# The expert layer of a hybrid decoder: a dense pass for samples and three prompt tiles in place of a gather

## The chip, the cores and the metric

The program runs on one NeuronCore of a Trainium2 chip. Its engines are TensorE (PE: matmuls into PSUM), VectorE (DVE), ScalarE (ACT), GpSimd (POOL) and SyncE (SP, which only issues DMAs); each runs its own list of instructions and they meet through semaphores. The metric is the device time of one execution in microseconds (us). The kernel before takes 1924.22 us, the median of 3 runs (1920.98 to 1928.87).

## The reference, cut to what matters

One layer of a decoder for 512 prompt tokens and 32 sample tokens (8 sequences of 4), all in 4-byte floats. A state-space mixer, two attentions and an output projection come first; the part that changes is the expert layer, a product-key mixture with 16384 experts of width 1024:

```python
q = (xc @ wq).reshape(c, 8, 2, 128)                 # 8 heads, two half queries
s1 = einsum('chd,kd->chk', q[:, :, 0], k1)          # 128 scores for the first key
s2 = einsum('chd,kd->chk', q[:, :, 1], k2)          # 128 for the second
v1, i1 = top_k(s1, 16); v2, i2 = top_k(s2, 16)
sc, ci = top_k(v1[..., :, None] + v2[..., None, :], 16)     # best 16 pairs of 256
expert = ia * 128 + ib                              # keys of the winning pairs
gate = softmax(sc)
a = einsum('chkd,cd->chk', u_tab[expert], xc)       # 128 experts a token
y = einsum('chk,chkd->cd', gate * gelu(a), v_tab[expert])
```

So each token uses 8 x 16 = 128 of 16384 experts; each of the two tables holds 16384 rows of 4 KB, 67 MB.

## The kernel before

The tokens stand in five tiles: four of 128 prompt tokens and one of 32 samples. The stages before the expert layer (projections, attentions, state-space blend, gate of the mixer) are not touched; the last of them ends at about 342 us. `experts` (L1042) then handles the tiles in the order samples, prompt tiles 0 to 3.

*Gathering.* The samples' experts are spread over four groups of 32 partitions, so they take 32 steps, a prompt tile takes 128: 544 steps in all. A step gathers one row of `peer_u` for each of the 128 partitions by an indirect DMA of GpSimd (`L1180`, 512 KB) into one of `RU = 7` slots, and, `LAG = 34` steps later, one row of `peer_v` (`L1189`) into one of `RV = 8`. VectorE forms the dot of the U row with the token's normed row (`L1346`), ScalarE a GELU per group of 16 steps and a diagonal matrix of the weights (`L1422`), and TensorE multiplies this diagonal with the V rows, two matmuls of 512 columns, summing in PSUM (`L1540`).

*Routing.* `route(k, b)` works out two heads of tile k, quarter b, on VectorE (`best`, `sums`, `numbers`, L1215 to 1285): two passes of eight maxima for 128 scores, the candidate pairs, their best 16, and the keys behind them by one-hot multiplications. `gates(k, b)` divides the exponentials that ScalarE made (`exps`). The list `due` puts these pieces, and the query matmuls that feed them (L1465 to L1503), at fixed steps of the gather loop, a tile ahead of their use.

*Order.* Each engine's list is written out by hand as the loops stand; nothing reorders it. GpSimd waits for a free slot (`s_dot`, `s_mm`) before each gather.

Of the kernel before, what the change touches and what calls it, by code (L numbers as in the profile page):

```python
# [19 lines left out]
AX = mybir.AxisListType  # L20
# [4 lines left out]
P = 128  # L25
# [22 lines left out]
SLOTS = PH * TOPK  # L48

# [909 lines left out]
def gate(nc, d, K):  # L959

    with Stage(nc, "gate") as S:
# [13 lines left out]
        with S.block() as block:  # L975
            @block.sync
            def _(sp):
# [7 lines left out]
                sp.dma_start(K.ident4[:, :], d["ident4"]).then_inc(K.s_small, 16)  # L985
                sp.dma_start(K.x[:, 0:4, :], d["x_tok"][0:SEQ, :].rearrange("(i p) n -> p i n", p=P)).then_inc(K.s_x, 16)
# [55 lines left out]
def experts(nc, d, K):  # L1042

    with Stage(nc, "peer") as S:  # L1050
# [27 lines left out]
        xnT = S.sb("xnT", [P, KD, P])  # L1080
# [638 lines left out]
```

## Time and profile before

| | |
|---|---|
| median of the timed runs | 1924.22 us |
| profiled execution: span | 1932.6 us (8.4 us over that median) |
| end of TensorE's last matmul, start of the last addition | 1928.38 us |
| TensorE, VectorE, ScalarE, GpSimd busy | 1477.8, 1073.3, 372.7, 1271.4 us |
| gathered by GpSimd's queue | 571.18 MB in 156928 packets |
| granted TensorE clock, mean | 0.937 of 2.4 GHz |

The profiled execution's span is the only time of that execution that the profile gives; the text sets its sums against this span. A matmul record in the trace shows start and duration; durations overlap in a stream, so the cost of one is read from the distance between starts or from a run of many. In the list by form a shape like `128x512 f32` is partitions by elements. A line of kernel.py (L1540) names where an instruction was written; what stands behind `<-` is read, what stands before is written. "Idle before, releaser" says for how long an engine had nothing to do and what ended it.

### The profile page before, as it was taken

To read this page: it belongs to the slowest core of one execution; us is meant where nothing else is said; L and a number is where in the kernel's file an instruction comes from. 1 tells how busy PE (TensorE), PEld (TensorE's weight loads), DVE (VectorE), ACT (ScalarE), POOL (GpSimd) and SP (SyncE) were. 2 spreads that over 40 slices of the span, in tenths; PEclk is the share of its full clock that TensorE was granted. 3 is DMA by queue.
4 is the path that set the end of the run, shared out by engine and by line. 5 is a ranking of instruction groups with operands and counts; after the bars stand their busy time and mean duration, and the time that the engine had idled before them with its cause. 6 is when DMAs were issued, how large, how long until landed. Compare 5 with 4: busy or idle time off the path is not lost.

```text
span 1932.6 us, 14654 instructions
## 1 busy us (share of the span) xinstructions
PE 1477.8 (76%) x4385; PEld 627.3 (32%) x4385; DVE 1073.3 (56%) x2669; ACT 372.7 (19%) x891; POOL 1271.4 (66%) x1303
## 2 busy tenths in 40 slices
PE   7096478697959977777997776789867777777789
PEld 3055256242314422222442222234322222222233
DVE  4932441486785884445499444447964444444430
ACT  1023223102212211111221111112211111111111
POOL 2902820067777677777777777777777777777773
PEclk9598668899989989999998999999999999999999
DMA  7004407179999899999999999999999999999996
GB/s 304 16 24 89 139 26 319 39 247 321 342 351 381 301 346 402 410 408 409 410 336 346 361 374 372 404 410 362 347 353 374 388 410 408 409 409 409 409 402 231
DMA packets 171053, 618.32 MB, mean 320 GB/s; under 512 B 19728, under 2 KB 25184, under 8 KB 169984
## 3 DMA queue, kind: packets, MB, share of 16 engines
q0 software_dynamic: 156928, 571.18, 77.3%
q1 hardware_dynamic: 14048, 46.22, 7.0%
q8 instruction: 36, 0.59, 0.1%
q14 instruction: 41, 0.34, 0.0%
HBM read 610.52 MB, written 5.19 MB: 319 GB/s over the span
## 4 chain that ended last, share of the span: by engine, by line
PE 24%; DMA 19%; POOL 16%; DVE 15%; issue 7%; ACT 1%; DVEq 0%; ACTq 0%
PE sb_peer_acc L1540 19%; DMA sb_kept_V<-peer_v,sb_kept_expert 17%; POOL sb_peer_U L1180 9%; POOL sb_kept_V L1189 7%; DVE sb_peer_U L1346 4%; PE sb_peer_pq L1465 4%; DMA sb_peer_U<-peer_u,sb_kept_expert 1%; DVE sb_peer_hot L1281 1%; DVE sb_peer_f L1284 1%; DVE sb_peer_idx L1233 1%; DVE sb_peer_idx L1225 1%; DVE sb_peer_left L1226 1%; DVE sb_peer_val L1230 1%; DMA sb_peer_U<-peer_u,sb_peer_es 1%; DVE sb_peer_hot L1283 1%
## 5 line engine op out<-in xcount | busy, mean ns | idle before, releaser
L1540 PE MATMUL sb_peer_acc<-sb_kept_V,sb_peer_dg 128*128 128x512 f32 (+1 forms) x2176 | 1051.9, 619 | 311.7 <-DMA sb_kept_V<-peer_v,sb_kept_expert 205.1
L1346 DVE CUSTOM_DVE_ANT_0 sb_peer_U<-sb_peer_U,sb_rows_xn 128x1024 f32<-128x1024 f32 x512 | 619.6, 1223 | 546.4 <-DMA sb_peer_U<-peer_u,sb_kept_expert 536.7
L1540 PEld LDWEIGHTS sb_peer_acc<-sb_kept_V,sb_peer_dg 128*128 128x128 f32 (+1 forms) x2176 | 380.9, 189 | 958.5 <-issue 504.2
L1189 POOL DMA_INDIRECT sb_kept_V<-peer_v,sb_kept_expert x512 | 550.2, 1075 | 168.8 <-issue 93.5
L1180 POOL DMA_INDIRECT sb_peer_U<-peer_u,sb_kept_expert x512 | 522.2, 1020 | 185.0 <-issue 151.1
L1422 ACT ACTIVATE sb_peer_dg<-sb_kept_ident,sb_peer_wt 128x128 f32<-128x128 f32 (+1 forms) x544 | 210.6, 395 | 1069.8 <-PE sb_peer_acc L1540 841.4
L1180 POOL DMA_INDIRECT sb_peer_U<-peer_u,sb_peer_es x32 | 43.0, 1344 | 142.5 <-DVE sb_peer_es L1285 122.2
L1465 PE MATMUL sb_peer_pq<-sb_rows_wq,sb_peer_xnT 128*128 128x512 f32 x256 | 114.2, 599 | 1.1 <-ACT sb_peer_xnT L1374 1.1
L459 PE MATMUL sb_proj_pz<-sb_proj_w_in,sb_proj_xT 128*128 128x512 f32 (+1 forms) x192 | 73.4, 544 | 8.1 <-DVE sb_proj_xT L317 8.1
L1465 PEld LDWEIGHTS sb_peer_pq<-sb_rows_wq,sb_peer_xnT 128*128 128x128 f32 x256 | 49.0, 192 | 63.8 <-issue 62.3
L459 PEld LDWEIGHTS sb_proj_pz<-sb_proj_w_in,sb_proj_xT 128*128 128x128 f32 x192 | 37.9, 200 | 42.7 <-issue 41.1
L622 POOL MEMSET sb_rows_wq<- 16x4096 f32 x1 | 3.5, 3504 | 68.2 <-POOLq L163 68.2
L436 PE MATMUL sb_proj_pt<-sb_kept_ident,sb_proj_zn 128*128 128x128 f32 (+1 forms) x29 | 4.8, 296 | 55.8 <-DVE sb_proj_zn L425 52.6
L1346 DVE DVE_READ_ACCUMULATOR2_ANT sb_peer_a<- 128x1 f32 x544 | 44.4, 82 | 0.0
L1346 DVE CUSTOM_DVE_ANT_0 sb_peer_U<-sb_peer_U,sb_peer_xs 128x1024 f32<-128x1024 f32 x32 | 38.2, 1222 | 7.1 <-DMA sb_peer_U<-peer_u,sb_peer_es 7.0
L1189 POOL DMA_INDIRECT sb_kept_V<-peer_v,sb_peer_es x32 | 35.7, 1116 | 9.7 <-issue 9.1
L691 PE MATMUL sb_blend_pp<-sb_kept_ident,sb_rows_wq 128*128 128x128 f32 x60 | 12.8, 381 | 37.6 <-DVE sb_rows_wq L853 37.6
L632 POOL TENSOR_TENSOR sb_blend_prod<-sb_tables_A,sb_tables_W 128x64 f32<-128x64 f32 x64 | 25.4, 397 | 18.9 <-ACT sb_y_wg L941 14.0
L225 POOL TENSOR_TENSOR sb_tables_W<-sb_tables_Lrev,sb_tables_bb 128x2048 f32<-128x2048 f32 x2 | 7.7, 3872 | 37.2 <-DVE sb_tables_A L389 37.1
L1369 ACT ACTIVATE sb_peer_rowq<-sb_peer_pq 128x512 f32<-128x512 f32 x17 | 10.1, 593 | 105.3 <-PE sb_peer_pq L1465 95.5
L1035 DVE TENSOR_TENSOR sb_rows_xn<-sb_gate_yT,sb_gate_sg 128x64 f32<-128x64 f32 x32 | 5.4, 270 | 43.2 <-ACT sb_gate_sg L1022 43.2
L393 DVE TENSOR_SCALAR sb_proj_memT<-sb_proj_memT,sb_proj_g 128x256 f32<-128x256 f32 x8 | 29.4, 3740 | 0.0
(259 smaller groups left out, 1079.3 us busy)
## 6 DMA issues: line engine op xcount, KB each, us to landing
sb_peer_U<-peer_u,sb_kept_expert POOLq DMA_INDIRECT x512, 6.6
sb_kept_V<-peer_v,sb_kept_expert POOLq DMA_INDIRECT x512, 6.6
sb_proj_w_in<-w_in SPq DMA_DIRECT2D x8, 640.0 KB, 10.7
sb_kept_V<-w_out SPq DMA_DIRECT2D x1, 4096.0 KB, 13.3
sb_proj_xT<-xT SPq DMA_DIRECT2D x8, 272.0 KB, 9.6
sb_proj_x<-x_tok SPq DMA_DIRECT2D x4, 512.0 KB, 12.4
sb_proj_w_mem<-w_mem SPq DMA_DIRECT2D x1, 2048.0 KB, 19.7
sb_blend_MT<-sb_rows_wq SPq DMA_DIRECT2D x8, 256.0 KB, 10.0
```

The costliest lines, as they stand in the source:

```text
L393: dve.tensor_scalar(memT[:, k, :], memT[:, k, :], g1[:, 1, k:k + 1], None, ALU.mult).then_inc(s_gain, 1)
L459: mm = pe.matmul(pz[j % 2][:r, c:c + w], xT[:, k, j * P:j * P + r], w_in[:, k, c:c + w], start=(k == 0), stop=(k == KD - 1))
L632: pool.tensor_tensor(prod[:, :, :, :], A8[:, :, :, :], widen(SPv[:, :, :, j], 1, 2), ALU.mult).then_inc(s_g, 1)
L1180: pool.indirect_dma_start(U[:, n % RU, :], None, d["peer_u"], bass.IndirectOffsetOnAxis(ap=rows(n), axis=0)).then_inc(s_u[n % RU], 16)
L1189: pool.indirect_dma_start(V[:, m % RV, :], None, d["peer_v"], bass.IndirectOffsetOnAxis(ap=rows(m), axis=0)).then_inc(s_v[m % RV], 16)
L1225: dve.max_index(idx[:r, m, 0:8], val[:r, m, 0:8], sc[m])
L1226: ins = dve.match_replace(left[:r, m, :], val[:r, m, 0:8], sc[m], -BIG)
L1230: ins = dve.max(val[:r, m, 8:16], left[:r, m, :])
L1346: dve.tensor_tensor_reduce(U[:, n % RU, :], U[:, n % RU, :], x, 1.0, 0.0, ALU.mult, ALU.add, a[:, g % 2, n % GRP:n % GRP + 1]).then_inc(s_ ...
L1422: act.activation(dst, src, ACT.Copy, scale=wt[:, g % 2, n % GRP:n % GRP + 1]).then_inc(s_dg, 1)
L1465: mm = pe.matmul(pq[:r, 0, :], xnT[:, c, 0:r], K.wq[:, c, 4 * b * P:4 * (b + 1) * P], start=(c == 0), stop=(c == KD - 1))
L1540: mm = pe.matmul(acc[:r, c, :], dg[:, n % RD, 0:r], V[:, n % RV, c * 512:(c + 1) * 512], start=(s == 0), stop=(s == count[k] - 1))
```

## The change

The samples and prompt tiles 0, 1 and 2 (416 tokens, `DT`) no longer gather. A dense loop goes over all experts in 128 blocks of 128 (`PK`): a block's U rows, stored transposed in a new input `peer_uT`, are the stationary operand of 8 matmuls with the 416 transposed tokens as moving operand (`activations`); ScalarE applies the GELU to the 128x416 result, VectorE multiplies it with the gates of this block, and the product is the stationary operand of the matmuls with the block's V rows (`values`), summed in seven PSUM banks over all blocks. SyncE loads U and V blocks three deep.

The gates must stand as a dense matrix experts x tokens. For each token VectorE builds a 128x128 matrix (`hotA`): row = slot, one at the first key, times the gate; GpSimd builds the like for the second key (`hotB`); TensorE multiplies the two (`spread`), four tokens in a batch, 104 batches. ScalarE copies them to SBUF, and SyncE stores them to `g_scratch` in DRAM (13 chunks) and reads them back for 8 blocks at a time. The loop starts when all 104 batches are spread.

Before that, all five projections come first, then the queries of the samples with tiles 0 and 1 (`group(0)`) and of tiles 2 and 3 (`group(1)`), with the weights stationary and 288 and 256 tokens moving. Scores are kept in SBUF. VectorE routes tile 0 and the samples; then four routes of tile 1, each followed by one-hot rows of eight batches; four of tile 2, each followed by ten; then 32 batches.

Tile 3 is still gathered: its routing is cut into seven pieces a quarter, one piece a block of the dense loop; dots (from block 10) and row additions (from block 27) follow at five per four blocks, and its V rows are now added on VectorE instead of TensorE.

The diff, cut to its core:

```diff
-                for n in range(NS):
...
-                    for c in range(2):
-                        mm = pe.matmul(acc[:r, c, :], dg[:, n % RD, 0:r], V[:, n % RV, c * 512:(c + 1) * 512],
-                                       start=(s == 0), stop=(s == count[k] - 1))
-                    mm.then_inc(s_mm, 1)
...
+                def u_block(i):
+                    if i >= 3:
+                        sp.wait_ge(s_um, i - 2)
+                    sp.dma_start(Ut[:, i % 3, :, :], d["peer_uT"][i, :, :, :]).then_inc(s_ut[i % 3], 16)
+
+                def v_block(i):
+                    if i >= 3:
+                        sp.wait_ge(s_vm, i - 2)
+                    sp.dma_start(Vt[:, i % 3, :], d["peer_v"][i * PK:(i + 1) * PK, :]).then_inc(s_vt[i % 3], 16)
...
+                for i in range(3):
+                    u_block(i)
+                    v_block(i)
+
+                for n in range(NB // 8):
+                    k, c = batches[8 * n]
+                    sp.wait_ge(s_ge, 8 * (n + 1))
+                    sp.dma_start(d["g_scratch"][:, :, c:c + NSMP, :].rearrange("g p t e -> p g t e"),
+                                 stg[:, n % 2, :, :, :]).then_inc(s_st[n % 2], 16)
+                for i in range(2):
+                    sp.wait_ge(s_st[i], 16 * ((NB // 8 + 1 - i) // 2))
+                gates_in(0)
+                gates_in(1)
+                for i in range(3, PK):
+                    u_block(i)
+                    if i % GI == 3 and i >= GI:
+                        if i // GI + 1 < NGR:
+                            gates_in(i // GI + 1)
+                    v_block(i)
...
+                for n, (k, c) in enumerate(batches):
+                    if n == bounds[k][0]:
+                        pool.wait_ge(s_kt, turns.index(k) + 1)
+                    if n >= 4:
+                        pool.wait_ge(s_gm, n - 3)
...
+                    for t in range(4):
+                        ins = pool.tensor_scalar(hotB[:, n % 4, t, :], iotaf[:, :], kT[:, 1, c + t:c + t + 1], None, ALU.is_equal)
+                    ins.then_inc(s_B, 1)
...
+                def first_hot(n):
...
+                    if n >= 4:
+                        dve.wait_ge(s_gm, n - 3)
...
+                    for t in range(4):
+                        ins = ts(hotA[:, n % 4, t, :], iotaf[:, :], kT[:, 0, c + t:c + t + 1], kT[:, 2, c + t:c + t + 1],
+                                 ALU.is_equal, ALU.mult)
+                    ins.then_inc(s_A, 1)
...
+                for b in range(4):
+                    route(T0, b)
+                route(S0, 0)
+                slots(T0)
+                slots(S0)
+                for b in range(4):
+                    route(T1, b)
+                    for n in bounds[T0][8 * b:8 * b + 8]:
+                        first_hot(n)
+                slots(T1)
+                for b in range(4):
+                    route(T2, b)
+                    for n in (bounds[S0] + bounds[T1])[10 * b:10 * b + 10]:
+                        first_hot(n)
+                slots(T2)
+                for n in bounds[T2]:
+                    first_hot(n)
...
+                for i in range(PK + 4):
+                    if i < PK:
...
+                        tt(gl[:, i % 3, :], gl[:, i % 3, :], Gr[:, g % 2, :, i % GI], ALU.mult).then_inc(s_w, 1)
+                    if i < 4 * PIECES:
+                        piece(T3, i // PIECES, i % PIECES)
...
+                    for n in paced(i, DOT0):
+                        dot(n)
+                    for m in paced(i, ADD0):
...
+                        add_row(m)
...
+                group_out(0)
+                turned_out(3)
+                turned_out(4)
+                group_out(1)
+                for b in range(4):
+                    exps(T0, b)
+                exps(S0, 0)
...
+                def activations(i):
+                    pe.wait_ge(s_ut[i % 3], 16 * (i // 3 + 1))
+                    if i:
+                        pe.wait_ge(s_gl, i)
+                    else:
+                        pe.wait_ge(s_ge, NB)
                     for c in range(KD):
+                        mm = pe.matmul(pp[:, 7, 0:DT], Ut[:, i % 3, c, :], xT[:, c, 0:DT], start=(c == 0), stop=(c == KD - 1))
+                    mm.then_inc(s_um, 1)
+
+                def values(i):
+                    first, final = i == 0, i == PK - 1
+                    pe.wait_ge(s_w, i + 1)
+                    pe.wait_ge(s_vt[i % 3], 16 * (i // 3 + 1))
+                    for j in range(3):
+                        c = COL[j]
                         for e in range(2):
+                            pe.matmul(pp[:, 2 * j + e, :], gl[:, i % 3, c:c + P], Vt[:, i % 3, e * 512:(e + 1) * 512],
+                                      start=first, stop=final)
                     for q in range(4):
+                        mm = pe.matmul(pp[q * NSMP:(q + 1) * NSMP, 6, 0:D // 4], gl[:, i % 3, COL[4]:COL[4] + NSMP],
+                                       Vt[:, i % 3, q * D // 4:(q + 1) * D // 4], start=first, stop=final)
+                    mm.then_inc(s_vm, 1)
+
+                activations(0)
+                for i in range(PK):
+                    if i + 1 < PK:
+                        activations(i + 1)
+                    values(i)
```

The order of the instructions, at the places that matter. TensorE at the start of the expert stage, before (`psc` holds scores, `pq` queries and turned rows, `acc` the sums; `dg` are the diagonals; `x8` counts written matmuls):

```order
L1510 MATMUL sb_peer_acc<-sb_kept_V,sb_rows_xn 32x256 x32
L1433 MATMUL sb_peer_pq<-sb_kept_ident,sb_rows_xn 128x32 x8
L1444 MATMUL sb_peer_pq<-sb_rows_wq,sb_peer_xnT 32x512 x32
L1449 MATMUL sb_peer_pq<-sb_kept_ident,sb_peer_rowq 128x128 x4
L1454 MATMUL sb_peer_psc<-sb_kept_keys,sb_peer_qT 32x128 x16
L1489 MATMUL sb_peer_acc<-sb_kept_V,sb_rows_xn 128x512 x16
L1433 MATMUL sb_peer_pq<-sb_kept_ident,sb_rows_xn 128x128 x8
L1465 MATMUL sb_peer_pq<-sb_rows_wq,sb_peer_xnT 128x512 x8
```

The same place after (one PSUM tile `pp` for all):

```order
L1626 MATMUL sb_peer_pp<-sb_kept_wo,sb_rows_xn 32x256 x32
L1630 MATMUL sb_peer_pp<-sb_kept_wo,sb_rows_xn 128x512 x64
L1643 MATMUL sb_peer_pp<-sb_kept_ident,sb_rows_xn 128x32 x8
L1643 MATMUL sb_peer_pp<-sb_kept_ident,sb_rows_xn 128x128 x16
L1652 MATMUL sb_peer_pp<-sb_peer_xT,sb_rows_wq 128x288 x48
L1667 MATMUL sb_peer_pp<-sb_kept_keys,sb_peer_qT 128x128 x8
L1673 MATMUL sb_peer_pp<-sb_kept_keys,sb_peer_qT 32x128 x4
```

Before, the first tile's scores and its gathers are under way while three projections are still to come; after, all 64 projection matmuls of the prompt stand ahead of the first query.

TensorE in the change, where the routing ends and the dense loop begins (`sb_rows_wq` is the room of the query weights, which by then holds the one-hot rows and the weighted activations):

```order
L1695 MATMUL sb_peer_pp<-sb_kept_ident,sb_peer_tab 128x128 x3
L1704 MATMUL sb_peer_pp<-sb_rows_wq 128x128 x128
L1738 MATMUL sb_peer_pp<-sb_peer_xT,sb_peer_Ut 128x416 x16
L1748 MATMUL sb_peer_pp<-sb_peer_Vt,sb_rows_wq 128x512 x6
L1751 MATMUL sb_peer_pp<-sb_peer_Vt,sb_rows_wq 32x256 x4
L1738 MATMUL sb_peer_pp<-sb_peer_xT,sb_peer_Ut 128x416 x8
L1748 MATMUL sb_peer_pp<-sb_peer_Vt,sb_rows_wq 128x512 x6
```

The spread of the third tile's 32 batches, 128 matmuls, stands whole ahead of the loop, and then activations of block i+1 come ahead of the values of block i.

VectorE in the change, between two routes of tile 1 (`hot` are the small one-hot rows inside a route, `tab` the table of keys, `sb_rows_wq<-sb_kept_iota,sb_peer_qT` the new 128x128 rows, whose keys lie in the room of `qT`):

```order
L1353 TENSOR_TENSOR sb_peer_hot<-sb_peer_rcb,sb_peer_iota 128x512
L1355 TENSOR_TENSOR sb_peer_hot<-sb_peer_hot,sb_peer_idxb 128x512
L1356 TENSOR_REDUCE sb_peer_tab<-sb_peer_hot 128x32
L1416 TENSOR_SCALAR sb_rows_wq<-sb_kept_iota,sb_peer_qT 128x128 x32
L1288 MAX sb_peer_val<-sb_kept_wo 128x8 x4
```

Where before a route was followed by dots of the gather loop, it is now followed by 32 or 40 one-hot instructions, while GpSimd's list holds 416 of the same form in a row.

## Rows read from the trace of the kernel before

**Rows 1.** The page's 40 slices, DMA row (tenths of mean share).

```profile
DMA  7004407179999899999999999999999999999996
```

**Rows 2.** Two stretches: us, busy (x) by engine, PEclk, DMA, GB/s.

```profile
1644.00:1868.00 224.00, 170.07 (x349) 58.93 (x349) 108.27 (x182) 35.03 (x94) 170.72 (x175) 1.00 1.03 409
1868.00:1928.00 60.00, 59.98 (x140) 26.50 (x140) 0.17 (x1) 12.92 (x33) 27.09 (x29) 1.00 0.76 282
```

**Rows 3.** Chain of waits in order: start us, us, what.

```profile
927.42 6.87 PE sb_peer_pq L1465 x16
...
1859.98 7.90 DMA sb_kept_V<-peer_v,sb_kept_expert
1868.02 60.34 PE sb_peer_acc L1540 x140
1928.38 1.22 DVE sb_kept_x L1316
```

**Rows 4.** ScalarE in order of time, gate stage: start us, us, what.

```profile
330.88 0.50 ACT L1022 ACTIVATE sb_gate_sg<-sb_gate_pq,sb_gate_bg 128x288 f32<-128x288 f32 x1 [1.44 <-PE sb_gate_pq L1005]
332.82 0.50 ACT L1022 ACTIVATE sb_gate_sg<-sb_gate_pq,sb_gate_bg 128x288 f32<-128x288 f32 x1 [1.44 <-PE sb_gate_pq L1005]
```

**Rows 5.** TensorE in order of time, start of the expert stage.

```profile
342.12 3.66 PE L1510 MATMUL sb_peer_acc<-sb_kept_V,sb_rows_xn 128*32 128x256 f32 x64 [1.57 <-PEq L975]
...
386.65 1.97 PE L1433 MATMUL sb_peer_pq<-sb_kept_ident,sb_rows_xn 128*128 128x128 f32 x8 [6.57 <-DVE sb_rows_xn L1212]
...
400.34 1.16 PE L1503 MATMUL sb_peer_psc<-sb_kept_keys,sb_peer_qT 128*128 128x128 f32 x8 [0.69 <-ACT sb_peer_qT L1380]
401.33 13.90 PE L1489 MATMUL sb_peer_acc<-sb_kept_V,sb_rows_xn 128*128 128x512 f32 x32
```

**Rows 6.** VectorE in order of time, one route: first and last.

```profile
366.29 0.89 DVE L1222 MAX8 sb_peer_val<-sb_peer_psc 128x8 f32<-128x128 f32 x4 [14.39 <-PE sb_peer_psc L1454]
...
380.45 0.19 DVE L1285 SCALAR_TENSOR_TENSOR sb_peer_es<-sb_peer_f 128x32 uint32<-128x32 f32 x1
```

**Rows 7.** GpSimd in order of time, 168 to 188 us.

```profile
168.90 0.39 POOL L625 COPY sb_tables_W<-sb_tables_s 128x256 f32<-128x256 f32 x1 [2.58 <-PE sb_blend_pp L743]
169.24 0.15 POOL L626 MEMSET sb_tables_W<- 128x32 f32 x1
...
187.01 0.35 POOL L632 TENSOR_TENSOR sb_blend_prod<-sb_tables_A,sb_tables_W 128x64 f32<-128x64 f32 x1
187.43 0.25 POOL L635 TENSOR_TENSOR sb_blend_part<-sb_blend_prod 128x32 f32<-128x32 f32 x1
```

**Rows 8.** VectorE and GpSimd in order of time, up to 97 us.

```profile
10.38 0.50 DVE L317 TENSOR_SCALAR sb_proj_xT<-sb_proj_xT,sb_proj_g 128x544 f32<-128x544 f32 x1 [2.46 <-DMA sb_proj_w_in<-w_in]
...
53.13 16.81 DVE L393 TENSOR_SCALAR sb_proj_memT<-sb_proj_memT,sb_proj_g 128x256 f32<-128x256 f32 x4
...
69.93 4.84 DVE L411 TENSOR_TENSOR sb_proj_sq<-sb_proj_z 128x640 f32<-128x640 f32 x1
...
95.73 0.80 DVE L411 TENSOR_TENSOR sb_proj_sq<-sb_proj_z 128x640 f32<-128x640 f32 x1
...
56.95 3.89 POOL L226 TENSOR_TENSOR sb_proj_tmp<-sb_tables_Lrev,sb_tables_bb 128x2048 f32<-128x2048 f32 x1
...
89.43 5.23 POOL L237 TENSOR_TENSOR sb_tables_Q<-sb_tables_Q,sb_proj_tmp 128x2304 f32<-128x2304 f32 x1
```

**Rows 9.** ScalarE by form: xcount, busy us, mean ns, idle before.

```profile
L1380 ACT ACTIVATE sb_peer_qT<-sb_peer_pq 128x512 f32<-128x512 f32 x17 | 10.2, 597 | 30.6 <-PE sb_peer_pq L1475 29.8 <-PE sb_peer_pq L1449 0.7
```

**Rows 10.** DMA issues: xcount, KB each, median us to landing.

```profile
sb_peer_U<-peer_u,sb_kept_expert POOLq DMA_INDIRECT x512, 6.6
...
sb_proj_x<-x_tok SPq DMA_DIRECT2D x4, 512.0 KB, 12.4
sb_proj_w_mem<-w_mem SPq DMA_DIRECT2D x1, 2048.0 KB, 19.7
```

**Rows 11.** VectorE by form from 340 us: count, busy, mean ns.

```profile
L1212 DVE SCALAR_TENSOR_TENSOR sb_rows_xn<-sb_kept_x,sb_peer_ss,sb_kept_g 128x1024 f32<-128x1024 f32 x4 | 5.1, 1285 | 0.1
```

More of the change, by code:

```diff
@@ new lines, in _ @@
+                add_out(0)
+                add_out(1)
+                rows(0)
+                add_out(2)
+                rows(1)
+                add_out(3)
+                rows(2)
+                add_out(4)
+                rows(3)
+                rows(4)
+                step(dve.tensor_copy(iota[:, :], iotaf[:, 0:TOPK]))
+                for b in range(4):
[7 more added lines that the diff above has]
+                        first_hot(n)
@@ L1493, in scores @@
-                def scores(k, b):
-                    r = ROWS[order[k]]
-                    pe.wait_ge(s_qe, part(k, b) + 1)
-                    if k == 1:
-                        pe.wait_ge(s_h, NT if b == 1 else NT - 1 if b else 1)
-                    else:
-                        pe.wait_ge(s_sr, part(k - 1, b) + 1)
-                    for m in range(4):
-                        hh = b * 4 + m
-                        mm = pe.matmul(psc[:r, b, m * P:(m + 1) * P], qT[:, hh, 0:r], keys[:, hh % 2, :], start=True, stop=True)
-                    mm.then_inc(s_sc, 1)
@@ new lines, in group, with slots @@
+                def group(g):
+                    for m in range(18):
+                        if m < 16:
+                            queries(g, m)
+                        if m % 4 == 1 and m > 4:
+                            scores(g, (m - 2) // 4)
+                def slots(k):
+                    n = turns.index(k)
+                    pe.wait_ge(s_tab, n + 1)
+                    if n:
+                        pe.wait_ge(s_kt, n)
+                    for e in range(3):
+                        if k == S0:
+                            mm = pe.matmul(pp[:, 4, e * NSMP:(e + 1) * NSMP], tabM[:, e, :, :].rearrange("p q j -> p (q j)"),
+                                           ident4[:, :], start=True, stop=True)
+                        else:
+                            mm = pe.transpose(pp[:, 4, e * P:(e + 1) * P], tab[:, k % 2, e, :], K.ident[:, :])
+                    mm.then_inc(s_tm, 1)
@@ new lines, in spread @@
+                def spread(n):
+                    pe.wait_ge(s_A, n + 1)
+                    pe.wait_ge(s_B, n + 1)
+                    if n >= 3:
+                        pe.wait_ge(s_ge, n - 2)
+                    for t in range(4):
+                        mm = pe.matmul(pp[:, 5 + n % 3, t * PK:(t + 1) * PK], hotB[:, n % 4, t, :], hotA[:, n % 4, t, :],
+                                       start=True, stop=True)
+                    mm.then_inc(s_gm, 1)
+                pe.wait_ge(K.s_wo, 16)
@@ new lines, in _ @@
+                for k in range(NT):
+                    project(k)
+                for k in (S0, T0, T1):
+                    turn(k)
+                pe.wait_ge(s_xe, 3)
+                pe.wait_ge(K.s_wq, 16)
+                group(0)
+                turn(T2)
+                turn(T3)
+                pe.wait_ge(s_xe, 5)
+                group(1)
+                slots(T0)
+                slots(S0)
+                for n in bounds[T0]:
+                    spread(n)
+                slots(T1)
```

697 lines of the change are left out of this document (390 added, 307 removed).

## The prediction

> **What bounds the kernel now.** I read the 40-slice picture first, then two stretches, then the chain of waits. The picture [rows 1] shows the DMA row at 9, once at 8, from the tenth slice nearly to the end. The stretches tell what TensorE does meanwhile: between 1644 and 1868 us it is busy 170 of 224 us at full clock (granted 1.00, the 2.4 GHz level), while the DMA engines stand at 1.03 and move 409 GB/s [rows 2]. The chain says the same: there a matmul step follows each time on a gathered transfer of 7.9 us [rows 3]. So the expert layer before is bound by gathered bytes: 544 steps of 1.05 MB are 571 MB, 1395 us at 409 GB/s, in the 1546 us from 386 us to the end.
>
> The question is what the dense pass costs on TensorE. Its price comes from rows in which TensorE waits for nothing: 16 records of a 128x512 matmul take 6.87 us, and the last 140 take 60.34 us [rows 3]: 0.4294 us a record, and the long run at granted clock 1.00 [rows 2] costs the same. Each written matmul leaves two records (L1489 shows 32 for 16 in the order [rows 5]), so it costs 0.859 us. The 128x288 matmuls of the gate stage leave TensorE eight records per 1.94 us, ScalarE waiting for each [rows 4]: 0.2425 us. The line through both gives 0.3493 us at 416 columns and 0.216 us at 256.
>
> The Trainium skill, TensorE: Matmul & The Clock Gate, section Back-to-back issue gap, gives N/2.4 + 2.5 ns at full clock, 216 ns at 512 columns, without a word on 4-byte operands. The row is twice that; by the rule the sum would be the fifth case below.
>
> **The change part by part.** All times stand on the profiled execution, whose span is 1932.6 us, 8.4 us above the median of the timed runs, 1924.22; I take the 8.4 off at the end. Up to 342.12 us TensorE's order is the same in both kernels.
>
> (1) All five output projections now come first: 3.66 us for the samples, then 13.8 us each for four tiles (32 records; one alone shows 13.90) [rows 5]: done at 401.
>
> (2) Three tiles are turned, 1.97 us each [rows 5], with copies and the last norm between. Estimate 9 us: 410.
>
> (3) First query group: 128 matmuls, 256 records at 0.2425 us, 62.1 us, and four rounds of scores, two tiles at 1.16 us each [rows 5] and a little for the samples, 2.6 us a round: 483. Two more turns, 8 us, then 256 records at 0.216 us, 55.3 us, and four rounds at 2.3 us: 555.
>
> (4) VectorE's routing. One route is 14.3 us, from the first maximum at 366.29 to the last instruction at 380.45 [rows 6]. The first scores are there from about 435 us, so five routes are done at about 514. Then VectorE must wait: ScalarE's exponentials are queued behind its copies of the second query group, which ends at 555. After the gates of five parts it is 560. Nothing covers these 43 us. Eight more routes lie ahead of the dense pass: 114.4 us. Two sets of gates with the turning of their tables: 6.9 us, an estimate.
>
> (5) One-hot rows. VectorE builds 416 and GpSimd 416, each 128x128, in bursts after the routes. VectorE's price is 0.2 us each when queued (four 128-element maxima in 0.89 us [rows 6]). GpSimd shows no such instruction: below it lies a 128x32 memset of 0.15 us, beside it a copy of 256 elements at 0.39 and an addition of 64 at 0.35 us; additions of 32 and 64 elements (0.25 and 0.35 us) extended to 128 give 0.55 us as upper end [rows 7]. I take 0.35, from the 64-element row, the nearest in kind.
>
> Whether the two engines run side by side decides more than these prices. From 53 us VectorE runs four TENSOR_SCALARs of 128x256 in 16.81 us beside GpSimd additions of about 4 us; each takes as long as one GpSimd instruction, though one of 128x544 takes 0.50 us while GpSimd is idle. L411 takes 4.84 us beside GpSimd and 0.80 us once GpSimd has ended at 94.7 [rows 8]. The one-hot rows have the same form (a 4-byte tensor with a scalar per partition) against GpSimd instructions that read and write SBUF. So a pair costs the sum, 0.2 + 0.35 = 0.55 us: 416 pairs are 228.8 us on the path. Side by side, the bursts between routes would cost VectorE 288 x 0.2 = 57.6 us and the last one GpSimd 128 x 0.35 = 44.8 us, together 102 us. I take 229 by the rows just named and keep 102 as the other end. With GpSimd at 0.55 us the sum is 312 us, at 0.15 us it is 146 us.
>
> The Trainium skill, SBUF — State Buffer, section Who interferes with whom, says that a VectorE instruction in a two-port mode and a GpSimd instruction exclude each other for the whole instruction. The rows from 53 us on agree; by the rule the term is 229 us, without it 102.
>
> Under the 2.2 us of a batch of four tokens lie its spread matmuls (8 records of 128x128, near the 1.16 us of the scores) and ScalarE's copy of 512 elements, 0.6 us [rows 9]. The last batch is spread at 560 + 114 + 7 + 229 = 910.
>
> (6) Gates through DRAM. The last of 13 chunks (2 MB) is written, and the first group of gate rows (1.7 MB) read, before the first weights. Loads among others landed after 12.4 us (0.5 MB) and 19.7 us (2 MB) [rows 10]; at 409 GB/s each needs about 5 us plus a start. I take 22 us for both, bounds 12 and 33; two blocks of activations, 11.2 us, run beneath. Values of block 0 start at 932.
>
> (7) The dense loop, 128 blocks. Per block: 8 matmuls of 416 columns, 16 x 0.3493 = 5.59 us; 6 of 512, 12 x 0.4294 = 5.15 us; four sample quarters, which ran 64 records in 3.66 us [rows 5], so 8 take 0.46 us. Sum 11.20, in all 1433 us, less the 11.2 already done: 932 + 1422 = 2354. Beside it lie a GELU and a gate multiplication of 416 elements (about 0.5 us each, needed 11 us after the activations); 1.25 dots and 1.25 row additions on VectorE, both priced by a three-operand pass of 1.29 us [rows 11], at most 9.6 us with a routing piece; and the loads. A block's loads are issued 22 and 28 us ahead of use and land in some 12 us, gathered rows in 6.6 [rows 10]. Bytes fall from 571 MB to 134 dense, 134 gathered and 55 of gates. I cost all this at nothing; a load that lands later than 22 us would stop TensorE once per block.
>
> (8) Tail: four additions of 1.2 us, four of 0.4, and the 3.0 us that now follow the last addition (1928.38 + 1.22 against 1932.6 [rows 3]): 9.5 us. The fourth tile's additions end before this.
>
> Sum: 2354 + 9.5 = 2363.5 us of profiled span; less 8.4, **2355 us**. The loop alone, 1433 us, exceeds the 1395 us of bytes that go, and routing, which lay under the gathers, stands ahead of the loop for 350 us (560 to 910).
>
> **The rivals.**
> Second case: no exclusion in the bursts. 229 becomes 102: 2228 us. For it: these instructions are short, and the gaps between GpSimd's could let VectorE in. Against: rows 8.
> Third case: GpSimd at 0.55 us or more, with exclusion: 416 x 0.2 = 83 us more, 2438.
> Fourth case: TensorE waits in the loop for loads or gate products, say 14 us a block: 128 x 2.8 = 358 us more, 2713. For it: two loads and 2.5 gathered row sets per block share the queues. Against: 22 us of lead against 12.4.
> Fifth case, the other side: the two records of a matmul overlap in a long stream, so that each costs half its spacing, 0.215 us at 512 columns and 0.175 at 416. A block is 2.79 + 2.58 + 0.23 = 5.60 us, the loop 717, the total 2355 - 716 = 1639, faster than before. It decides from 7.8 us a block downward, since (2355 - 1924)/128 = 3.4. For it: no row here. Against: 140 records in a row at 0.431 us. The Trainium skill's gap, named above, comes to about this case.
>
> **How the numbers follow.** First case 0.62, second 0.20, third 0.10, fourth 0.05, fifth 0.03. The prediction is the first, 2355 us, its own range 2270 to 2440 (GpSimd at 0.15 or 0.55 us). With the second case and some 13 us for steps 2 and 6 below it the range is 2215 to 2440; the fourth, the fifth and part of the third lie outside. About 0.5% is what a measurement of this kernel can tell from no change. Slower by over 0.5%: 0.96; within: 0.01; faster: 0.03.
>
> **What would show it.** In the changed profile: 128 periods of 11.2 us with TensorE near 100% at granted clock 1.0 (5.6 is the fifth case, 14 the fourth); bursts of 17 to 22 us on VectorE, 0.55 us an instruction (6 to 8 us and 0.2 is the second case); a VectorE wait of some 40 us ending near 557; the first value matmul near 932; DMA share well under 0.7 in the loop. I am wrong in kind if the period is under 8 us or the loop starts before 700 us.

## The result and the profile after

The changed kernel takes 2345.94 us, the median of 4 runs (2345.33 to 2346.12); the kernel before takes 1926.55 us in the runs beside it. The ratio is 1.215, 95% interval 1.210 to 1.221: slower, by 419 us. The forecast was 2355 us. It is 9 us off, but by luck in part: three errors of 60, 41 and 10 us went in different directions, and one step behind the forecast, the exclusion, was wrong.

The DMA row of the page after, in tenths, answers to [rows 1]: the queues no longer fill.

```profile
DMA  6025080000322342444556656656566566565442
```

The stretches after answer to [rows 2]. Columns: us; busy (count) of PE, weight loads, VectorE, ScalarE, GpSimd; granted clock, DMA share, GB/s.

```profile
485.00:560.00 75.00, 66.59 (x342) 58.65 (x343) 31.50 (x165) 15.81 (x34) 0.67 (x2) 0.97 0.00 1
574.00:780.00 206.00, 101.06 (x583) 93.17 (x583) 193.14 (x812) 45.45 (x81) 170.54 (x277) 0.69 0.26 86
780.00:855.00 75.00, 54.53 (x256) 47.45 (x256) 36.10 (x119) 19.11 (x32) 72.34 (x124) 0.68 0.31 102
872.00:2330.00 1458.00, 1458.00 (x4559) 683.16 (x4560) 471.50 (x815) 77.19 (x146) 306.14 (x256) 1.00 0.56 199
```

Three stages with three limits: up to 780 us VectorE is busy 193 of 206 us (routes and bursts of one-hot rows), then GpSimd 72 of 75 us, and from 872 us on TensorE without a gap at granted clock 1.00, while the DMA engines move 199 GB/s.

TensorE in order of time (start us, us, ..., idle before), start of the expert stage [rows 5] and entry into the dense loop:

```profile
342.76 3.66 PE L1626 MATMUL sb_peer_pp<-sb_kept_wo,sb_rows_xn 128*32 128x256 f32 x64 [1.57 <-PEq L978]
346.35 55.20 PE L1630 MATMUL sb_peer_pp<-sb_kept_wo,sb_rows_xn 128*128 128x512 f32 x128
...
489.95 2.21 PE L1652 MATMUL sb_peer_pp<-sb_peer_xT,sb_rows_wq 128*128 128x256 f32 x9 [1.11 <-ACT sb_peer_xT L1520]
...
855.16 7.91 PE L1738 MATMUL sb_peer_pp<-sb_peer_xT,sb_peer_Ut 128*128 128x416 f32 x16 [0.78 <-ACT sb_rows_wq L1565]
863.78 5.83 PE L1738 MATMUL sb_peer_pp<-sb_peer_xT,sb_peer_Ut 128*128 128x416 f32 x16 [0.70 <-ACT sb_rows_wq L1603]
871.88 7.11 PE L1748 MATMUL sb_peer_pp<-sb_peer_Vt,sb_rows_wq 128*128 128x512 f32 x12 [2.28 <-DVE sb_rows_wq L1484]
```

VectorE: the end of its wait for the exponentials, the first and the fifth burst (a route lies before each), and the start of the last tile's rows, with GpSimd's beside them in the fence after:

```profile
555.57 0.18 DVE L1393 TENSOR_REDUCE sb_peer_dn<-sb_peer_ex 128x2 f32<-128x32 f32 x1 [41.54 <-ACT sb_peer_ex L1553]
...
573.72 9.57 DVE L1416 TENSOR_SCALAR sb_rows_wq<-sb_kept_iota,sb_peer_qT 128x128 f32<-128x128 f32 x32
...
674.24 12.14 DVE L1416 TENSOR_SCALAR sb_rows_wq<-sb_kept_iota,sb_peer_qT 128x128 f32<-128x128 f32 x40
...
777.83 5.34 DVE L1416 TENSOR_SCALAR sb_rows_wq<-sb_kept_iota,sb_peer_qT 128x128 f32<-128x128 f32 x18
```

```profile
777.36 18.79 POOL L1230 TENSOR_SCALAR sb_rows_wq<-sb_kept_iota,sb_peer_qT 128x128 f32<-128x128 f32 x32 [3.41 <-ACT sb_peer_qT L1558]
```

VectorE pays 0.30 us an instruction in all three places, GpSimd 18.79 / 32 = 0.59. In the first burst GpSimd stands still until 577.05 us, so it shows both prices of VectorE's rows (columns: us, busy (count), granted clock, DMA share, GB/s):

```profile
573.70:577.00 3.30, 3.28 (x13) 0.50 0.00 0
577.10:583.00 5.90, 5.90 (x20) 0.80 0.01 3
```

That is 0.25 us alone and 0.295 us beside GpSimd: dearer by a sixth, not by GpSimd's whole instruction.

The loop in steady state on TensorE, one block and the next start:

```profile
1500.67 5.85 PE L1738 MATMUL sb_peer_pp<-sb_peer_xT,sb_peer_Ut 128*128 128x416 f32 x16
1506.36 5.31 PE L1748 MATMUL sb_peer_pp<-sb_peer_Vt,sb_rows_wq 128*128 128x512 f32 x12
1511.61 0.64 PE L1751 MATMUL sb_peer_pp<-sb_peer_Vt,sb_rows_wq 128*32 128x256 f32 x8
1512.17 5.85 PE L1738 MATMUL sb_peer_pp<-sb_peer_xT,sb_peer_Ut 128*128 128x416 f32 x16
```

A block takes 1512.17 - 1500.67 = 11.50 us, the forecast said 11.20. Single records start 0.35 us apart at 416 columns and 0.43 us at 512, as the line through [rows 3, 4] gave; the excess stands at the sample quarters and at the change to them: the last record of 512 columns starts at 1511.08 us and the first quarter at 1511.61, 0.53 us apart instead of 0.43. The chain at the entry (start us, us, what) shows the trip of the gates through DRAM, 7.47 + 8.29 us:

```profile
855.04 7.47 DMA g_scratch<-sb_rows_wq
...
862.53 8.29 DMA sb_rows_wq<-g_scratch
...
870.92 0.92 DVE sb_rows_wq L1484
...
871.88 7.11 PE sb_peer_pp L1748 x12
```

### The profile page after: what moved, and what is told of

Its sections match the earlier page's. It is cut to its first block, busy times and chain, and to the rows that moved or that the text cites. A ratio compares the mean times of both kernels' runs of the same rounds, so it can differ in the third digit from the quotient of the medians.

```text
span 2344.2 us, 20766 instructions
## 1 busy us (share of the span) xinstructions
PE 2062.0 (88%) x7788; PEld 1122.0 (48%) x7788; DVE 957.3 (41%) x2474; ACT 270.0 (12%) x553; POOL 679.3 (29%) x887
## 4 chain that ended last, share of the span: by engine, by line
PE 74%; DVE 10%; issue 1%; DMA 1%; ACT 0%; DVEq 0%
PE sb_peer_pp L1738 31%; PE sb_peer_pp L1748 28%; PE sb_peer_pp L1652 5%; DVE sb_rows_wq L1416 4%; PE sb_peer_pp L1751 3%; PE sb_peer_pp L1704 3%; PE sb_peer_pp L1630 2%; PE sb_peer_pp L1667 1%; DVE sb_peer_hot L1353 0%; DVE sb_peer_tab L1356 0%; DVE sb_peer_idx L1300 0%; DVE sb_peer_idx L1291 0%; DVE sb_peer_left L1292 0%; DMA sb_rows_wq<-g_scratch 0%; DMA g_scratch<-sb_rows_wq 0%
## 5 line engine op out<-in xcount | busy, mean ns | idle before, releaser
L1738 PE MATMUL sb_peer_pp<-sb_peer_xT,sb_peer_Ut 128*128 128x416 f32 x2048 | 751.3, 520 | 1.5 <-ACT sb_rows_wq L1565 0.8
L1748 PE MATMUL sb_peer_pp<-sb_peer_Vt,sb_rows_wq 128*128 128x512 f32 x1536 | 682.0, 593 | 2.3 <-DVE sb_rows_wq L1484 2.3
L1738 PEld LDWEIGHTS sb_peer_pp<-sb_peer_xT,sb_peer_Ut 128*128 128x128 f32 x2048 | 379.5, 190 | 340.7 <-issue 340.7
L1748 PEld LDWEIGHTS sb_peer_pp<-sb_peer_Vt,sb_rows_wq 128*128 128x128 f32 x1536 | 292.3, 190 | 350.7 <-issue 347.8
L1243 POOL DMA_INDIRECT sb_rows_wq<-peer_u,sb_peer_expert x128 | 166.9, 1304 | 778.3 <-DVE sb_peer_a L1454 680.1
L1230 POOL TENSOR_SCALAR sb_rows_wq<-sb_kept_iota,sb_peer_qT 128x128 f32<-128x128 f32 x416 | 252.2, 628 | 338.1 <-ACT sb_peer_qT L1558 300.7
L1704 PE MATMUL sb_peer_pp<-sb_rows_wq 128*128 128x128 f32 x832 | 154.6, 355 | 138.0 <-DVE sb_rows_wq L1416 113.8
L1249 POOL DMA_INDIRECT sb_rows_xn<-peer_v,sb_peer_expert x128 | 139.2, 1088 | 379.7 <-DVE sb_kept_x L1475 182.9
L1704 PEld LDWEIGHTS sb_peer_pp<-sb_rows_wq 128*128 128x128 f32 x832 | 139.8, 259 | 152.8 <-DVE sb_rows_wq L1416 107.0
L1454 DVE CUSTOM_DVE_ANT_0 sb_rows_wq<-sb_rows_wq,sb_rows_xn 128x1024 f32<-128x1024 f32 x128 | 154.1, 1219 | 0.3
```

The costliest lines, as they stand in the source:

```text
L1230: ins = pool.tensor_scalar(hotB[:, n % 4, t, :], iotaf[:, :], kT[:, 1, c + t:c + t + 1], None, ALU.is_equal)
L1243: pool.indirect_dma_start(Ug[:, n % RU, :], None, d["peer_u"], bass.IndirectOffsetOnAxis(ap=expert[:, n:n + 1], axis=0)).then_inc(s_ug[n % ...
L1249: pool.indirect_dma_start(Vg[m % RV], None, d["peer_v"], bass.IndirectOffsetOnAxis(ap=expert[:, m:m + 1], axis=0)).then_inc(s_vg[m % RV], 16)
L1454: dve.tensor_tensor_reduce(Ug[:, n % RU, :], Ug[:, n % RU, :], K.xn[:, 3, :], 1.0, 0.0, ALU.mult, ALU.add, a[:, g % 2, n % GRP:n % GRP + 1 ...
L1704: mm = pe.matmul(pp[:, 5 + n % 3, t * PK:(t + 1) * PK], hotB[:, n % 4, t, :], hotA[:, n % 4, t, :], start=True, stop=True)
L1738: mm = pe.matmul(pp[:, 7, 0:DT], Ut[:, i % 3, c, :], xT[:, c, 0:DT], start=(c == 0), stop=(c == KD - 1))
```

## The experiments

All are compared with the changed kernel's 2345.94 us (span 2344.2), unless another is named. Each is a single run, unless a range is given; the four runs of the changed kernel lie within 0.8 us.

**Do the two engines' one-hot rows exclude each other?** The bursts above cost VectorE 9.57 / 32 = 0.30 us an instruction, not the forecast's 0.55. That can be no exclusion, or an exclusion met only where both queues are full. Two runs take one engine's rows away.

```diff
-                for n, (k, c) in enumerate(batches):
+                for n, (k, c) in enumerate(batches[:4]):
...
-                    pe.wait_ge(s_B, n + 1)
+                    pe.wait_ge(s_B, min(n + 1, 4))
```

> GpSimd builds its one-hot rows for the first four batches only, and the spread uses those again (so the gates are wrong); VectorE builds all of its own. Theory A, no exclusion: VectorE's instruction costs 0.25 us alone (13 in 3.30 us while GpSimd was idle) and 0.295 beside GpSimd, and GpSimd's price of 0.58 us is its own. Then the last 32 batches are no longer paced by GpSimd at 2.33 us each but by VectorE (1.0 us) or TensorE (1.13 to 2.04 us): the dense loop starts at 795 to 830 instead of 855, time 2286 to 2321 us. Theory B, exclusion as predicted (a pair costs the sum of both): VectorE alone is back at 0.20 us an instruction, the loop starts at 780 to 805, time 2271 to 2296 us. What decides is VectorE's time for 32 in a row: 8.0 us or more is A, 6.4 is B.

Measured: 2280.35 us. VectorE in order of time, the second burst and the last tile, and TensorE's entry into the loop:

```profile
597.96 8.29 DVE L1416 TENSOR_SCALAR sb_rows_wq<-sb_kept_iota,sb_peer_qT 128x128 f32<-128x128 f32 x32
...
754.36 32.94 DVE L1416 TENSOR_SCALAR sb_rows_wq<-sb_kept_iota,sb_peer_qT 128x128 f32<-128x128 f32 x128 [1.17 <-ACT sb_peer_qT L1558]
...
789.29 5.82 PE L1738 MATMUL sb_peer_pp<-sb_peer_xT,sb_peer_Ut 128*128 128x416 f32 x16 [0.78 <-ACT sb_rows_wq L1565]
```

0.26 us each, theory A's side of the mark (8.0 us for 32). The time does not decide: it lies 6 us below theory A's range and inside theory B's 2271 to 2296, because the last tile's rows start at 754 us instead of 778 and the loop at 789. What decides is the price of 0.26 us, which was to be 0.20 by theory B.

```diff
                 def first_hot(n):
+                    if n >= 4:
+                        return
...
-                    pe.wait_ge(s_A, n + 1)
+                    pe.wait_ge(s_A, min(n + 1, 4))
```

> VectorE builds its one-hot rows for the first four batches only, and the spread uses those again (so the gates are wrong); GpSimd builds all of its own. Theory A, no exclusion: GpSimd needs 0.58 us an instruction by itself, 416 x 0.58 = 243 us from 559: the loop starts at about 806 instead of 855, time 2297 us. Theory B, exclusion: GpSimd's record held time in which VectorE had the port; alone it takes 0.35 us, the last tile's batches follow its routing at about 690 and end at 735, time 2226 us.

Measured: 2311.37 us. GpSimd in order of time:

```profile
579.08 163.01 POOL L1230 TENSOR_SCALAR sb_rows_wq<-sb_kept_iota,sb_peer_qT 128x128 f32<-128x128 f32 x272 [8.40 <-PE sb_peer_pp L1706]
744.43 73.89 POOL L1230 TENSOR_SCALAR sb_rows_wq<-sb_kept_iota,sb_peer_qT 128x128 f32<-128x128 f32 x128 [2.34 <-ACT sb_peer_qT L1560]
```

73.89 / 128 = 0.577 us alone, against 72.34 / 124 = 0.583 beside VectorE (the stretch from 780 us above). So the price is GpSimd's own, and theory B (0.35 us, 2226 us) is out. The time is 14 us over theory A's 2297: the loop starts at 820 instead of 806, in the main because GpSimd still waits 8.4 us for the first batch and 2.3 us for the last tile's keys.

**Then what held VectorE in [rows 8]?** VectorE's form there has one scalar and one operation, and GpSimd's has two tensor operands. Four runs change form and size.

```diff
-                        ins = ts(hotA[:, n % 4, t, :], iotaf[:, :], kT[:, 0, c + t:c + t + 1], kT[:, 2, c + t:c + t + 1],
-                                 ALU.is_equal, ALU.mult)
+                        ins = ts(hotA[:, n % 4, t, :], iotaf[:, :], kT[:, 0, c + t:c + t + 1], None, ALU.mult)
```

> VectorE's 416 one-hot instructions become plain multiplications by one scalar per partition, the form of L393 (so the gates are wrong); number, size and order stay. Theory H: it is the form with two operations that keeps the one-hot rows free of GpSimd; in L393's form a VectorE instruction waits for the GpSimd instruction of 0.58 us, a pair costs 0.78 us, a burst of 32 beside a busy GpSimd 15 us or more instead of 9.5, the last phase about 100 us instead of 75: time 2370 to 2400 us. Theory J: it was GpSimd's additions with two tensor operands that held VectorE at L393; beside GpSimd's TENSOR_SCALAR the multiplication costs 0.20 to 0.26 us: time 2330 to 2346 us.

Measured: 2331.92 us, theory J. VectorE's first burst, and four beside GpSimd in the last phase:

```profile
574.94 4.12 DVE L1416 TENSOR_SCALAR sb_rows_wq<-sb_kept_iota,sb_peer_qT 128x128 f32<-128x128 f32 x20
...
788.85 0.97 DVE L1416 TENSOR_SCALAR sb_rows_wq<-sb_kept_iota,sb_peer_qT 128x128 f32<-128x128 f32 x4 [0.81 <-PE sb_peer_pp L1703]
```

0.206 us each, 0.24 beside GpSimd: L393's own form is not held by GpSimd's TENSOR_SCALAR. Three more kernels keep this VectorE form and change GpSimd's instruction, first its form:

```diff
-                        ins = pool.tensor_scalar(hotB[:, n % 4, t, :], iotaf[:, :], kT[:, 1, c + t:c + t + 1], None, ALU.is_equal)
+                        ins = pool.tensor_tensor(hotB[:, n % 4, t, :], iotaf[:, :], K.ident[:, :], ALU.mult)
```

> As the kernel with one-scalar rows on VectorE (0.206 us an instruction alone, 0.245 beside GpSimd's TENSOR_SCALAR), and GpSimd's 416 instructions become multiplications of two 128x128 tensors (so the gates are wrong). Theory J, the form: GpSimd's two-operand instructions hold VectorE off, as at L393; VectorE's mean rises to GpSimd's price of some 0.4 to 0.5 us beside it, four in a row take 1.6 us or more. Theory M, the size: an instruction of 128 elements is mostly start, in which VectorE is free, whatever its form; four in a row stay at 1.0 us.

Measured: 2323.25 us. GpSimd while VectorE routes, then GpSimd and VectorE side by side in the last phase:

```profile
559.60 6.29 POOL L1230 TENSOR_TENSOR sb_rows_wq<-sb_kept_iota,sb_kept_ident 128x128 f32<-128x128 f32 x15
...
789.66 14.50 POOL L1230 TENSOR_TENSOR sb_rows_wq<-sb_kept_iota,sb_kept_ident 128x128 f32<-128x128 f32 x35
...
789.72 14.53 DVE L1416 TENSOR_SCALAR sb_rows_wq<-sb_kept_iota,sb_peer_qT 128x128 f32<-128x128 f32 x35
```

Both engines run 35 instructions, one for one, 0.41 us each, and neither has a gap (VectorE's rows wait 1.2 us in all). While VectorE was routing, GpSimd's cost 6.29 / 15 = 0.42 us; VectorE's alone cost 0.206. This is the picture of [rows 8], brought back by the form of GpSimd's instruction: theory J, since theory M had 1.0 us for four. But the holding goes one way. GpSimd pays no more beside VectorE's rows than beside its routes, so a pair costs GpSimd's own price, 0.41 us, and not the sum of 0.42 and 0.21, 0.63 us. Then its size, one instruction per batch in place of the loop over four tokens:

```diff
+                    ins = pool.tensor_scalar(hotB[:, n % 4, :, :], widen(iotaf[:, :], 1, 4), kT[:, 1, c:c + 1], None, ALU.is_equal)
```

> As the kernel with one-scalar rows on VectorE, and GpSimd makes one TENSOR_SCALAR of 128x512 per batch instead of four of 128x128 (so the gates are wrong). Theory J, the form: VectorE stays free, four in a row 1.0 us or less beside GpSimd. Theory M, the size: 512 elements hold VectorE for most of GpSimd's instruction (some 1 us), so a burst of 32 beside it takes 10 us or more instead of 6.6, and single VectorE instructions of 0.8 us or more appear.

Measured: 2304.10 us. Both engines in the last phase:

```profile
789.47 14.91 POOL L1229 TENSOR_SCALAR sb_rows_wq<-sb_kept_iota,sb_peer_qT 128x512 f32<-128x512 f32 x9
...
790.76 1.42 DVE L1415 TENSOR_SCALAR sb_rows_wq<-sb_kept_iota,sb_peer_qT 128x128 f32<-128x128 f32 x4 [0.34 <-PE sb_peer_pp L1702]
```

Four in a row take 1.23 to 1.42 us, a burst of 32 takes 8.3 to 8.6 us, and the longest single instruction is 0.716 us. That meets neither theory's marks: over theory J's 1.0 us for four, under theory M's 10 us and 0.8 us. So size adds delay in this form too (0.31 to 0.36 us an instruction instead of 0.24), though VectorE is not held for the whole of GpSimd's 1.6 us.

```diff
+                    ins = pool.tensor_tensor(hotB[:, n % 4, :, :], widen(iotaf[:, :], 1, 4), widen(kT[:, 1, c:c + 4], 2, PK), ALU.mult)
```

> As the kernel with one-scalar rows on VectorE, and GpSimd makes one multiplication of two 128x512 tensors per batch (so the gates are wrong). Theories J and M both hold VectorE off here: single VectorE instructions of 0.8 us or more, a burst of 32 beside a busy GpSimd 10 us or more. If VectorE stays at 0.25 us even here, theory N: neither form nor size at this scale, and what held L393 is something of that place.

Measured: 2326.12 us. GpSimd in the first burst's time, and that burst on VectorE:

```profile
579.18 4.03 POOL L1229 TENSOR_TENSOR sb_rows_wq<-sb_kept_iota,sb_peer_qT 128x512 f32<-128x512 f32 x4 [0.53 <-PE sb_peer_pp L1702]
...
574.53 11.21 DVE L1415 TENSOR_SCALAR sb_rows_wq<-sb_kept_iota,sb_peer_qT 128x128 f32<-128x128 f32 x32
```

Bursts of 11.21 to 11.39 us, single instructions up to 1.167 us: held, as both theories said, and theory N is out. Together: beside two tensor operands on GpSimd a one-scalar instruction of VectorE lasts as long as GpSimd's; beside one tensor and a scalar it is delayed by 0.03 us (128 elements) to 0.15 us (512). Why is not shown, and the two-operation rows of the changed kernel were not run beside the two-tensor form.

The Trainium skill, SBUF — State Buffer, section Who interferes with whom, which the forecast names, lets a VectorE instruction in a two-port mode and a GpSimd instruction shut each other out for the whole instruction. No row names the mode an instruction ran in. The one-scalar rows at 0.206 us alone and 0.24 us beside GpSimd instructions of 0.59 us show no such thing; beside the two-tensor form VectorE is held as the rule says, 35 for 35, but GpSimd is not (0.41 us against 0.42).

**VectorE's wait of 41.5 us.** Three routes of tile 1 move ahead of it, and the bursts come earlier.

```diff
                 route(S0, 0)
+                for b in (1, 2, 3):
+                    route(T1, b)
                 slots(T0)
                 slots(S0)
```

> Three routes of tile 1 move ahead of VectorE's wait for the exponentials (41.5 us in the changed kernel), and the bursts of one-hot rows come earlier, so that GpSimd never runs dry; all work stays. Theory A: GpSimd's 416 x 0.58 = 243 us from 559 now set the end of the gate stage, about 806 to 815 instead of 855: time 2297 to 2306 us. Theory B: a pair costs 0.58 us on VectorE, 416 x 0.58 = 241 us plus five routes of 14.9 and 14 us of gates from 560: 890, time 2380 us. Theory C, the wait is not on the path: 2346 us as before.

Measured: 2323.29 us, 23 us less, so theories B and C are out and the wait was on the path, but about half its gain went into a new wait. GpSimd in order of time:

```profile
592.99 16.86 POOL L1235 TENSOR_SCALAR sb_rows_wq<-sb_kept_iota,sb_peer_qT 128x128 f32<-128x128 f32 x28 [4.36 <-PE sb_peer_pp L1715]
610.91 2.56 POOL L1235 TENSOR_SCALAR sb_rows_wq<-sb_kept_iota,sb_peer_qT 128x128 f32<-128x128 f32 x4 [1.06 <-PE sb_peer_pp L1715]
617.48 16.86 POOL L1235 TENSOR_SCALAR sb_rows_wq<-sb_kept_iota,sb_peer_qT 128x128 f32<-128x128 f32 x28 [4.01 <-PE sb_peer_pp L1715]
```

Its ring of four batches is full before VectorE comes back from a route of 15 us; such gaps sum to 19 us. That is why theory A's 2297 to 2306 was missed; the larger ring tried below takes most of them away.

**The sample quarters.**

```diff
-                    for q in range(4):
+                    for q in range(4 if final else 0):
```

> The four 32x256 sample matmuls are left out of 127 of the 128 blocks (the samples' sum then holds one block only); all else as in the changed kernel, 4-byte. Theory F: all of the 0.30 us by which the block of 11.50 exceeds the predicted 11.20 lies at the quarters and at the changes to and from them (0.10 us each side, 0.10 in them), the records of 416 and 512 columns being spaced 0.35 and 0.43 us as predicted. Then the block falls to 5.59 + 5.15 = 10.74 us, time 2346 - 127 x 0.76 = 2249 us. Theory G: each record is stretched by the loads and the other engines; then only the quarters' own 0.56 us goes, block 10.94, time 2275 us.

Measured: 2247.80 us; theory F said 2249, theory G 2275. One block on TensorE:

```profile
1500.69 5.75 PE L1738 MATMUL sb_peer_pp<-sb_peer_xT,sb_peer_Ut 128*128 128x416 f32 x16
1506.28 5.31 PE L1748 MATMUL sb_peer_pp<-sb_peer_Vt,sb_rows_wq 128*128 128x512 f32 x12
1511.43 5.75 PE L1738 MATMUL sb_peer_pp<-sb_peer_xT,sb_peer_Ut 128*128 128x416 f32 x16
```

5.59 and 5.15 us, to the digit the forecast's two large terms. The quarters cost 0.76 us a block, 0.56 in them and 0.20 at the changes to and from them (5.69 and 5.25 us above against 5.59 and 5.15 here).

**Is TensorE the loop's only limit?** ScalarE turns U and V blocks and the rows into 2-byte copies, VectorE writes the weighted activations so.

```diff
-                        mm = pe.matmul(pp[:, 7, 0:DT], Ut[:, i % 3, c, :], xT[:, c, 0:DT], start=(c == 0), stop=(c == KD - 1))
+                        mm = pe.matmul(pp[:, 7, 0:DT], Ub[:, i % 3, c, :], xb[:, c, 0:DT], start=(c == 0), stop=(c == KD - 1))
...
+                        if i + 2 < PK:
+                            u_half(i + 2)
```

> The operands of the dense loop's matmuls (U and V blocks, turned rows, weighted activations) are made 2-byte by ScalarE copies and VectorE's write; all else as in the changed kernel. Theory A, TensorE alone bounds the loop: the block falls from 11.50 us of TensorE to what comes next. Bytes per block with tile 3's gathers are 1.05 + 0.43 + 1.31 = 2.8 MB, 6.8 us at 409 GB/s, and 3.6 us without the gathers; VectorE needs 0.9 + 2.5 x 1.27 + 2.1 = 6.2 us. Loop 790 to 900 us instead of 1472, time 1660 to 1775 us. Rival D, something else also stands near 11.5 us a block (loads, gate products or the chain from activation to value): time over 2200 us. Rival E, 2-byte records keep their spacing and only their number halves (5.8 us of TensorE a block, loads collide with it): 1750 to 1900 us.

Measured: 1608.41 us, under the kernel before. Its stretch of 500 us in the loop, columns as above:

```profile
1000.00:1500.00 500.00, 292.76 (x1397) 114.94 (x1422) 307.50 (x386) 198.28 (x248) 245.90 (x199) 0.85 1.03 410
```

TensorE is busy 293 of 500 us, and the DMA engines stand at 1.03 and 410 GB/s, the limit of the kernel before [rows 2]. Theory A holds in kind; the loop, 722 us (871.65 to 1594), came out under its 790 to 900, because it counted the gates' 55 MB in the loop, where half of them, the store, lies ahead of it: 134 + 134 + 27 = 295 MB at 410 GB/s are 720 us. This kernel rounds the operands of the loop to 2 bytes, where the kernel before and the reference multiply the table rows in 4; the tables in DRAM stay in 4 bytes.

**A version that beats both.** The 2-byte loop with the reordered gate stage and a ring of eight batches for GpSimd; then also the gates stored as 2-byte numbers.

```diff
-                    if n >= 4:
-                        pool.wait_ge(s_gm, n - 3)
+                    if n >= 8:
+                        pool.wait_ge(s_gm, n - 7)
```

> The 2-byte loop, with VectorE's three routes moved into its wait, and eight instead of four batches of room for GpSimd's one-hot rows. Theory A: the gate stage now lasts GpSimd's 416 x 0.585 = 243 us plus a few us, and ends at 808 to 818 instead of 855, and the loop's 725 us, set by 295 MB at 410 GB/s, follow unchanged: 1608 - 40 = 1568 us (1560 to 1578). Rival: the room of GpSimd was not what kept the reordered kernel at -23 us; then 1585 us.

Measured: 1573.12 us (1572.35 to 1574.30), ratio to the kernel before 0.814 (0.811 to 0.818), in theory A's 1560 to 1578. Reorder and ring together give 35 us, where the reorder gave 23 in the 4-byte kernel; GpSimd's gaps are down to 1.69, 3.51 and 2.34 us.

```diff
-    d["g_scratch"] = nc.dram_tensor("g_scratch", (NGR, P, DT, GI), F32, kind="Internal").ap()
+    d["g_scratch"] = nc.dram_tensor("g_scratch", (NGR, P, DT, GI), BF16, kind="Internal").ap()
```

> As the reordered 2-byte kernel, and the gates are stored and read as 2-byte numbers: 13.6 MB fewer written and read. Theory A, the loop is bound by bytes: 13.6 MB at 410 GB/s, 33 us less than the kernel beside it (25 to 40, with the first read shorter by 3 us). Rival K: the loop waits for single gathered rows to come round (VectorE waits for V rows, GpSimd for VectorE), not for bytes; then no change (within 8 us).

Measured: 1538.80 us (1536.40 to 1540.34), ratio 0.796 (0.793 to 0.800). 34 us less for 13.6 MB less in the loop (33 us at 410 GB/s): bytes are the limit, and rival K, which forecast no change, is out. The gathered V rows that K names do fill 60% of the chain of waits after 820 us in both kernels, some 19 us each.

## Why the forecast was right, and where it was not

*Steps 1 to 3*: 401, 410, 483 and 555 us were forecast; the rows show the projections done at 401.5, the queries starting at 407.7, the second group at 490 and its last scores at 553.4. Right.

*Step 4*: the wait of VectorE, 43 us ending at 557, was 41.54 ending at 555.57. A route takes 14.9 us, not 14.3 (558.78 to 573.72): 8 x 0.6 = 5 us more. The two sets of gates with their turns took 12 us instead of 6.9 (2 after the fourth burst, 10 after the eighth).

*Step 5* is the one that failed. "A pair costs the sum" does not hold for these instructions; both prices were too low as well, 0.30 and 0.58 us against 0.2 and 0.35. Nor do [rows 8] show a sum: there VectorE's instruction lasts as long as GpSimd's, and where that came back (two tensor operands) a pair cost GpSimd's 0.41 us alone. Measured as the second rival words it, side by side, the bursts are 288 x 0.30 = 87 us on VectorE, and the last tile 77 us at GpSimd's pace (777.83 to 855.16): 164 us, between the rival's 102 and the forecast's 229. A pair in the last phase costs 0.58 us, almost the forecast's 0.55, but because GpSimd alone costs it. With 10 us more from step 4 the loop's first activations begin at 855 instead of 910.

*Step 6*: 15.8 us for store and load instead of 22. The first values start at 871.88 instead of 932: 60 us early.

*Step 7*: right in mechanism, TensorE without a gap, and in the price of the large records; the quarters were mis-sized, 0.76 instead of 0.46 us (128 x 0.30 = 38 us). Values from 871.88 to 2334.94 are 1463 us against 1422: 41 us more. The row of [rows 5] has 64 records of this form in a stream and could not show the cost of changing to them and back, 0.20 of the 0.30 us.

*Step 8*: 2334.94 to 2344.2, 9.3 us against 9.5.

*The offset*: the forecast took 8.4 us off for profiled execution against median; after, the span is 1.8 us under its own run's time, and in every run on record that lists both it is 1.7 to 2.9 us under. So the execution shown of before was one longer than the median, and 8.4 us should not have come off. 10 us.

Sum: 2363.5 - 60 + 41 = 2344.5 of span, against 2344.2.

The sign was decided by two terms that held: 128 blocks at TensorE's 4-byte price, 1472 us, are longer than the 1395 us of gathered bytes that bound the kernel before, and gates and routing stand ahead of the loop. The 2-byte loop cuts the first term alone and drops to 722 us, on the DMA limit; the reordered gate stage cuts the second by 35. Not tried: a 4-byte split with fewer dense and more gathered tiles, which would set TensorE against the queues. The fifth rival, records overlapping, is out: 0.43 us at 512 columns through the whole loop.

## What to carry to other kernels

Price a dense pass by records at the operand's width before trading bytes for it; here 4-byte matmuls at 11.5 us a block lost to gathers, and 2-byte ones at the DMA limit won, at the price of rounded operands. Ask of a forecast that came true whether its terms did: the largest uncertain one was off by 65 us. Two engines sharing a slowdown in one place is evidence for that pair of instruction forms only; an instruction of the new form, run alone, costs one run and settles it.

## What the runs showed of the hardware beyond that

The change between the large matmuls (128 columns of weights) and the quarters (32 columns of weights, 32 output partitions) costs TensorE 0.10 us each way in the changed kernel; none is seen between the 416- and the 512-column groups (starts 0.35 us apart across the border). With 2-byte operands a written matmul leaves one record instead of two. Eight activations take 1.42 us in the reordered 2-byte kernel, 0.178 us each against 0.70 at 4 bytes:

```profile
863.53 1.58 PE L1780 MATMUL sb_peer_pp<-sb_rows_wq,sb_kept_wo 128*128 128x416 bf16 x8
864.95 1.46 PE L1790 MATMUL sb_peer_pp<-sb_kept_wo 128*128 128x512 bf16 x6
```

The Trainium skill, TensorE: Matmul & The Clock Gate, section Back-to-back issue gap, gives N/2.4 + 2.5 ns for a single matmul at full clock; for 416 columns that is, as an estimate, 176 ns. The first row agrees, at granted clock 1.00. At 4 bytes a matmul of 416 columns costs about four times as much as at 2, 0.70 us.
